# Moving the sum of two weight quarters from GpSimd to VectorE in a two-layer decoder trunk

**Profile.** How to read it: one execution, slowest core, us unless ns; L and a number is a source line. 1 busy time by engine, 2 the same in 40 slices (tenths; PEclk the granted TensorE clock), 3 DMA queues, 4 the chain that set the end, 5 groups by cost and what they waited for, 6 DMA issues and landing times.

```text
span 1465.1 us, 21072 instructions
## 1 busy us (share of the span) xinstructions
PE 1446.0 (99%) x8674; PEld 1284.1 (88%) x8674; DVE 942.4 (64%) x1075; ACT 715.5 (49%) x945; POOL 390.2 (27%) x330
## 2 busy tenths in 40 slices
PE   9999999999999999999999999999999999999997
PEld 7978998889898898989898799988898989899995
DVE  6345555746469777676992465747455686867678
ACT  6335423535344564645662454325444364646464
POOL 2001730300053333434140018103001613333331
PEclk9999999999999999999999999999999999999999
DMA  8423132431345777879553223124304478777773
GB/s 287 169 91 100 56 144 69 143 134 33 139 106 121 192 189 184 188 184 249 125 200 122 66 94 130 58 95 170 109 30 138 107 158 194 180 183 184 193 173 87
DMA packets 102591, 204.18 MB, mean 139 GB/s; under 512 B 4960, under 2 KB 21088, under 8 KB 101472
## 3 DMA queue, kind: packets, MB, share of 16 engines
q1 hardware_dynamic: 78208, 156.52, 31.6%
q0 software_dynamic: 22848, 44.05, 17.9%
q10 hardware_dynamic: 1440, 2.27, 0.4%
HBM read 196.52 MB, written 6.29 MB: 138 GB/s over the span
## 4 chain that ended last, share of the span: by engine, by line
PE 91%; DVE 5%; ACT 2%; issue 1%; POOL 1%; DMA 0%; DVEq 0%; ACTq 0%; POOLq 0%
PE proj L909 25%; PE proj L911 25%; PE proj L910 25%; PE work L909 3%; PE work L910 3%; PE work L911 3%; PE work L938 2%; DVE w_lo L1762 1%; PE work L974 1%; PE work L984 1%; PE work L964 1%; PE work L1066 1%; PE proj L901 1%; ACT w_hi L1365 1%; PE work L1045 0%
## 5 line engine op out<-in xcount | busy, mean ns | idle before, releaser
L1762 DVE TENSOR_TENSOR w_lo<-w_raw,w_hi 128x2048 fp32r<-128x2048 f32 (+1 forms) x79 | 172.5, 2183 | 186.2 <-ACT w_hi L1365 186.1
L909 PE MATMUL proj<-hT_hi,w_hi 128*128 128x256 f32 (+1 forms) x800 | 258.2, 323 | 0.3 <-DVE w_lo L1772 0.3
L910 PE MATMUL proj<-hT_lo,w_hi 128*128 128x256 f32 (+1 forms) x800 | 257.1, 321 | 0.0
L911 PE MATMUL proj<-hT_hi,w_lo 128*128 128x256 f32 (+1 forms) x800 | 257.1, 321 | 0.0
L909 PE MATMUL proj<-w_hi,hT_hi 128*128 128x512 f32 (+1 forms) x640 | 238.0, 372 | 1.1 <-DVE hT_lo L2012 1.1
L911 PE MATMUL proj<-w_hi,hT_lo 128*128 128x512 f32 (+1 forms) x640 | 232.2, 363 | 0.0
L910 PE MATMUL proj<-w_lo,hT_hi 128*128 128x512 f32 (+1 forms) x640 | 231.9, 362 | 0.0
L1365 ACT ACTIVATE w_hi<-w_raw 128x2048 fp32r<-128x2048 f32 (+1 forms) x79 | 139.2, 1762 | 142.4 <-PE proj L911 137.2
L1772 DVE TENSOR_TENSOR w_lo<-w_more,w_hi 128x2048 fp32r<-128x2048 f32 x64 | 149.4, 2335 | 89.3 <-ACT w_hi L1374 89.3
L1374 ACT ACTIVATE w_hi<-w_more 128x2048 fp32r<-128x2048 f32 x64 | 122.7, 1917 | 151.4 <-PE proj L911 130.4
L909 PEld LDWEIGHTS proj<-hT_hi,w_hi 128*128 128x128 f32 x800 | 152.0, 190 | 12.3 <-DVE w_lo L1772 0.6
(11 more groups left out here) (242 smaller groups left out, 2897.6 us busy)
## 6 DMA issues: line engine op xcount, KB each, us to landing
w_raw<-in_w_in_dram SPq DMA_DIRECT2D x28, 768.0 KB, 4.4
w_raw<-in_w_up_dram SPq DMA_DIRECT2D x20, 1024.0 KB, 5.4
w_more<-in_w_down_dram SPq DMA_DIRECT2D x18, 1024.0 KB, 8.5
w_more<-in_w_down_dram POOLq DMA_DIRECT2D x36, 512.0 KB, 8.0
w_raw<-in_x_wkv_dram SPq DMA_DIRECT2D x15, 1024.0 KB, 5.2
w_raw<-in_w_down_dram SPq DMA_DIRECT2D x14, 1024.0 KB, 5.1
w_more<-in_w_up_dram POOLq DMA_DIRECT2D x28, 512.0 KB, 7.5
w_more<-in_w_up_dram SPq DMA_DIRECT2D x12, 1024.0 KB, 5.8
```

Of the source, the lines that this page charges most:

```text
L909: nc.tensor.matmul(dst, l_hi, r_hi, start=first, stop=False, skip_group_check=more)
L910: nc.tensor.matmul(dst, l_hi, r_lo, start=False, stop=False, skip_group_check=more)
L911: return nc.tensor.matmul(dst, l_lo, r_hi, start=False, stop=last, skip_group_check=more)
L1762: nc.vector.tensor_tensor(w_lo[:, slot, :, 0:cols], w_raw[:, raw, :, 0:cols], w_hi[:, slot, :, 0:cols].bitcast(F32), ALU.subtract).then_in ...
```

**Old kernel.**

- time, median of 3 runs: 1466.85 us (1465.91 to 1467.54)
- profiled execution: 1466.9 us, span 1465.1 us
- busy: TensorE matmul, VectorE, ScalarE, GpSimd: 1446.0 (99%), 942.4 (64%), 715.5 (49%), 390.2 (27%) us
- chain that ended last: PE 91%, DVE 5%, ACT 2%, issue 1%, POOL 1%
- w_lo of the products, VectorE (line 1772), from w_more: 149.4 us, 64 instructions of 2335 ns
- w_hi of the products, ScalarE (line 1374), from w_more: 122.7 us, 64 instructions of 1917 ns

**Computes.**

```python
D_MODEL = 1024; SEQ = 512; DEPTH = 2; D_FF = 4 * D_MODEL
def reference(x, mem, positions, norm_g, w_in, ..., w_up, w_down):
    for l in range(DEPTH):
        g = norm_g[l]
...
        h = rms_norm(x, g[4])
        f = jnp.square(jax.nn.relu(h @ w_up[l])) @ w_down[l]
        x = x + rms_norm(f, g[5])
    return x
```

**Patch.** The sum `f = c + a` of each phase, four GpSimd instructions over a quarter each (128x512 elements), becomes one VectorE instruction over the whole (128x2048). It stands in VectorE's order before the `w_lo` of the first down product (even phases), or after the `w_lo` of the second up product (odd phases). Its waits are those of before, except that VectorE's own order replaces the one on the normed tokens; GpSimd, which keeps that wait ahead of the third quadrant sum, now only issues the adding transfers in this part.

```diff
-SUM_STEPS = 4
+SUM_STEPS = 1
...
+            def second_sum(l, p):
+
+                c, a, f = (weights_in(BUFFERS[p][q]) for q in "caf")
+                dve.wait_ge(dma_added["c"], nth(dma_added["c"], l, 32 * (p + 1)))
+                r, n = load_number(p, "a")
+                dve.wait_ge(r_loaded[r], nth(r_loaded[r], l, 16 * n))
+                if p:
+                    g = (p + 1) // 2
+                    b = product_block(g - 1, "m4") if p % 2 else up_block(g, "p7")
+                    dve.wait_ge(w_lo_done, nth(w_lo_done, l, b + 1))
+                nc.vector.tensor_tensor(f, c, a, ALU.add).then_inc(t_made, 1)
...
                 late_sum(l, 0, "m5")
+                second_sum(l, 0)
                 product_lo(l, 0, "m1")
...
                 up_add(l, g, "p3", 1)
+                second_sum(l, 2 * g)
                 product_lo(l, g, "m1")
...
                     product_lo(l, g + 1, "p2")
+                    second_sum(l, 2 * g + 1)
                     return
...
-            def second_sum(l, p):
-
-                c, a, f = (weights_in(BUFFERS[p][q]) for q in "caf")
-                pool.wait_ge(dma_added["c"], nth(dma_added["c"], l, 32 * (p + 1)))
-                loaded(l, p, "a")
-                if p == 0:
-                    pool.wait_ge(turned_lo, nth(turned_lo, l, 2 * TURNED["n3", T - 1] + 2))
-                elif p % 2:
-
-                    pool.wait_ge(w_lo_done, nth(w_lo_done, l, block_of(p - 1, "4") + 1))
-                else:
-                    pool.wait_ge(w_lo_done, nth(w_lo_done, l, block_of(p - 1, "7") + 1))
-                for k in range(SUM_STEPS):
-                    nc.gpsimd.tensor_tensor(f[:, k], c[:, k], a[:, k], ALU.add).then_inc(t_made, 1)
-
...
                 add_by_dma(l, 0, "c", "d")
-                second_sum(l, 0)
+                pool.wait_ge(turned_lo, nth(turned_lo, l, 2 * TURNED["n3", T - 1] + 2))
                 third_quadrant(l)
...
                     if p < PHASES - 1:
                         add_by_dma(l, p + 1, "c", "d")
-                        second_sum(l, p + 1)
```

**Predicted.** TensorE was taken to bound the kernel, so the moved sum gains nothing; about 0.1 us lost in each of six odd phases, 0.6 us in all, gave 1467.5 us, range 1464.8 to 1472.5.

**Effect.** Slower: a run takes 0.82% more time than it did.

The changed kernel takes 1478.89 us (median, 1477.84 to 1479.63) against 1466.89 us (four runs of the kernel before, the three of the table above among them): ratio 1.0082, 95% interval 1.0064 to 1.0099. It is 12 us slower, beyond the range. GpSimd is busy 286.6 us in place of 390.2, VectorE 956.2 in place of 942.4: the work moved as meant, and the time went up.

What follows compares the result with a forecast made beforehand.

Steps and rivals of the forecast that it cites:

- the strongest case for slower: Six odd phases: late w_hi and late transfer each exceed the slack by about 0.5 us, 6 us in all, 1473 us.
- TensorE bounds the part, so taking work from GpSimd gains nothing there.: Feed-forward part, 480 to 735 us: TensorE busy 254.19 of 255.00 us, so gain is bounded by 0.8 us of idle.
- In odd phases the copy of the third product's weights starts 0.8 us late, inside 1.4 us of slack.: Odd phases: the sum ends near 582.3, the next w_hi started near 581.6; 0.8 us late, inside 1.4 us.
- In odd phases one half of the transfer into `f` goes out 4 us late, lands around 600 and costs 0.1 us per phase.: Odd phases: adding transfers start near 582.4, just ahead of the pair at 586.10; one of that pair about 4 us late.
- In even phases `w_lo` is 1.0 us late, inside the slack, and no wait reaches TensorE.: Even phases: the sum falls into a VectorE gap of 1.31 us, making w_lo 1.0 us late, just inside the slack.

**Why the prediction was wrong.**

The prediction was 1467.5 us, no real difference, with 1473 us as the strongest case for slower; the time is 1478.89 us. Odd phases are the up projections, even ones the down projections; products are counted in the order in which they run.

- *TensorE bounds the part, so taking work from GpSimd gains nothing there.* Right. With the odd sums moved ahead of the first up product's `w_lo`, six of the even ones given back to GpSimd and eight of the 14 sums still on VectorE, the kernel took 1466.37 us, the time of the kernel before.
- *In odd phases the copy of the third product's weights starts 0.8 us late, inside 1.4 us of slack.* Right: it is 0.72 us late in each of the six phases, and the next copy has caught up.
- *In odd phases one half of the transfer into `f` goes out 4 us late, lands around 600 and costs 0.1 us per phase.* This is the step that failed. The chain was the right one, its size was not. In the phase that the prediction read the half went out 6.8 us late and landed at 603.7 (601.7 by the clock of the kernel before), 3.0 us after the copy for the sixth up product could have begun; 1.1 us of slack took some, where the prediction had 1.4. TensorE lost 1.06 to 1.86 us in each of six phases, 9.1 us in all against the 0.6 us of the sum. The estimate took only the places in the queue into account, and these are about half of it: with half as much again of room for them, that half of the transfer went out 6.5 us earlier and landed only 0.9 us earlier, the odd phases still lost 4.3 us, and the kernel, with a new loss of 2.4 us elsewhere, took 1476.22 us. The estimate left out that four half-quarters of 512 KB, which had gone out as two pairs 9 to 10 us apart, now follow each other within the same DMA engines, which were already full and moved only about 205 GB/s of such data. The first pair left 5.8 us late, and the last half landed 5.8 us later than before.
- *In even phases `w_lo` is 1.0 us late, inside the slack, and no wait reaches TensorE.* Wrong in its end: a loss put at nothing was 3.2 us. That `w_lo` of the first down product was 0.8 us late, without harm; but the estimate stopped there. Behind it in VectorE's order stands the sum of activations for the next product (VectorE's and then ScalarE's rows after the change):

```profile
619.06 1.22 DVE L1835 TENSOR_TENSOR u<-u 128x1024 f32<-128x1024 f32 x1
...
623.22 2.29 DVE L1772 TENSOR_TENSOR w_lo<-w_raw,w_hi 128x2048 fp32r<-128x2048 f32 x1 [0.54 <-ACT w_hi L1374]
```

```profile
620.31 1.06 ACT L1428 ACTIVATE a_hi<-u 128x1024 fp32r<-128x1024 f32 x1 [2.25 <-DVE u L1835]
621.28 1.91 ACT L1374 ACTIVATE w_hi<-w_raw 128x2048 fp32r<-128x2048 f32 x1
```

  ScalarE waits 2.25 us for that sum (line 1835) before its copies `a_hi` and `w_hi`. Before the change the wait was shorter:

```profile
615.66 1.06 ACT L1428 ACTIVATE a_hi<-u 128x1024 fp32r<-128x1024 f32 x1 [1.46 <-DVE u L1823]
```

  So the second product's `w_lo`, at 623.22, is 0.8 us late too, and here TensorE waits: 0.6 us in five of six groups, 3.2 us in all. Giving these sums back to GpSimd while the odd ones stay late doesn't help: the kernel took 1481.24 us, as GpSimd's sum then waits for the late transfers.
- *The strongest case for slower, both delays in odd phases about 0.5 us over the slack, 6 us in all*: it had the right transfer, but the late `w_hi` of the third product cost nothing, the transfer alone cost 9.1 us, and nothing was added for the even phases.

The main cause of the measured 12 us is thus the place of the sum in VectorE's order in odd phases. GpSimd had begun it as soon as the last down product's `w_lo` was done; VectorE comes to it only two blocks later, 10.6 us, and being 4.8 us faster makes up less than half. With that one sum moved ahead of the first up product's `w_lo`, and the same work on VectorE, the kernel took 1469.63 us: 9.3 us came back, so VectorE's additional work in itself isn't the cause. The rest is the even phases, where the sum pushes a chain with little slack (0.8 us of delay cost 0.6); with those sums given back to GpSimd as well it took 1466.37 us.

**What to carry to other kernels.**

An instruction moved to a faster engine with a full order of its own starts when that engine comes to it: compare when its result is ready, not how long it takes, and put it at the earliest place where its inputs are there. If transfers hang on the result, ask what they will stand next to: two bursts with a pause between them may each have fitted while one double burst does not. And follow a delay through the order behind it to the next block and the one after, since the block that takes it without harm may hand it on to one with less slack.

**What the runs showed of the hardware.**

- Transfers that add into their destination held the DMA engines about 1.8 times as long per byte as plain loads. In the changed kernel the engines moved 204 GB/s from 590 to 596 us, with adding transfers alone, and 373 GB/s from 586.3 to 588 us, with plain loads alone, and were full in both. From 585 to 603 us, where the two overlap, 2.27 MB of GpSimd's queue took 69.8% of the engines' 18 us, or 5.5 us per MB, and 2.10 MB of plain loads 36.0%, or 3.1 us per MB.
- With 2048 bytes of descriptor room three transfers of 512 KB went out and the issue of the fourth waited 6.05 us, until the second of them had landed (at 595.7); with 3072 bytes the fourth and the fifth went at once.
- VectorE's subtraction of 128x2048 took 2.97 us beside GpSimd's sum in one place of the kernel before and 4.48 us beside its third quadrant sum, against 2.29 us in the same places after the change:

```profile
572.31 2.97 DVE L1772 TENSOR_TENSOR w_lo<-w_more,w_hi 128x2048 fp32r<-128x2048 f32 x1 [1.32 <-ACT w_hi L1374]
443.17 4.48 DVE L1762 TENSOR_TENSOR w_lo<-w_raw,w_hi 128x2048 fp32r<-128x2048 f32 x1
```

  No time of the kernel is shown to hang on it. The Trainium skill, "SBUF — State Buffer", section "Who interferes with whom", has that a VectorE instruction with two inputs in SBUF contends with a GpSimd instruction that reads SBUF; these rows agree.
